# Rope's cosine part written back into the projection's bank, the sine part added by one product

## The chip, the cores and the metric

The program runs on the 8 cores of one Trainium2 chip, every core with the same instructions and its own data, without exchange between cores. Cores 0 to 3 take four prompt sequences of 256 tokens each, cores 4 to 7 one sample of 1,024 tokens each. The metric is the device time of the slowest core, in microseconds (us), as the median of several runs.

## The reference

Two layers of a trunk, each with four token mixers in parallel on one modulated norm, an output projection, and a SwiGLU FFN; a final norm. The change touches the rotary embedding of the retention mixer's queries and keys. Cut to that:

```
h = _rms_norm(x, g_norm1) * (1.0 + sc1) + sh1
proj = h @ w_in
a, uv, p, r = jnp.split(proj, [2 * GROUP_W, 4 * GROUP_W, 5 * GROUP_W], axis=-1)
ya, yb, yc = conv(a), gated_mlp(uv), pool(p)
qf, kf, qb, kb, v, g = jnp.split(r, 6, axis=-1)
if rotate:      # the samples
    qf, kf, qb, kb = rope(qf), rope(kf), rope(qb), rope(kb)
# rope, for each half of the 64 channels of a head:
#   x1, x2 = halves;  [x1*cos - x2*sin, x1*sin + x2*cos]
o_f, s_f = scan(qf, kf, v, decay, s0);  o_b, s_b = the same, backwards
x = x + ga1 * (concat([ya, yb, yc, yd]) @ w_out)
```

The prompt cores run the same instructions with a cosine table of ones and a sine table of zeros.

## The kernel before

Activations lie transposed: channels on the 128 partitions, 1,024 tokens along the free dimension, worked in two halves of 512. The residual `xT` is float32, the normed input `hT` and the weights are bfloat16. Each engine has a program of its own, written out by hand in order; semaphores tie them. The eight banks of PSUM are four rings: `big` (banks 0 to 2), `duo` (3, 4), `turn` (5, 6) and `solo` (7). `Ring.take` on TensorE waits until the bank's previous content was read, by ScalarE (`by_act`) or VectorE (`by_dve`). Weights come in chunks of about 1 MB into four slots of `wring`; GpSimd issues a chunk's load once TensorE has read the chunk before it in that slot.

Each layer starts with the heads: 16 units, `UNITS` = (kind, head, half), halves outermost. Units 0 to 3 are the keys and 4 to 7 the queries of the first half, 8 to 15 the same of the second. Keys use the weight chunk `rk`, queries `rq`. The first load of `rq` is issued by GpSimd once x of the second half has arrived to a point, not after a matmul. For a unit

- TensorE projects (`pe_project`, L458): 8 matmuls of 128x512 into a bank of `big`.
- VectorE (`dve_heads`, L1127 and L1128) multiplies the bank by the cosine table and by the sine table, each into a bfloat16 tile of `raw`, which has two places per part.
- TensorE (`pe_rope`, L465 and L466) adds the two in a bank of `duo`: `raw`'s cosine part through the identity `ident`, its sine part through the permutation `Pm`. This comes behind the projection of the next unit.
- ScalarE (`act_heads`, L855) copies the bank to `QK`.

The norm of the second half of the tokens is made within the heads, from unit `H1_AT` on (3 in layer 0, 0 in layer 1): squares by ScalarE (`act_sq`, L811, in layer 0 eight of them in front of the copy of unit 3; in layer 1 they come earlier), pair sums by VectorE (`dve_pairs`, L1093), statistics by TensorE (`pe_stats`, L447, four matmuls into `solo`), the root by ScalarE (`act_rs`, L820 and L823), then for four units two `dve_scale` on VectorE (L1103) and two `act_shift` on ScalarE (L829) each. Unit 8 is the first that reads the second half of `hT`, piece by piece (`fine`).

After the heads TensorE projects the pool mixer in four projections through `big` (`pe_pool_proj`, into `p`), then the values (`pe_values`, L511), then the convolution, and so on. `pe_mod` (L439) computes modulation vectors at some points; its chunks are `ada`.

Of the kernel before, what the change touches and what calls it, by code (L numbers as in the profile page):

```python
# [8 lines left out]
BF16 = mybir.dt.bfloat16  # L9
ALU = mybir.AluOpType  # L10
AF = mybir.ActivationFunctionType
# [14 lines left out]
H1_AT = (3, 0)  # L26
# [206 lines left out]
def _emit(counts, final):  # L233
# [12 lines left out]
    with contextlib.ExitStack() as st:  # L246
# [56 lines left out]
        Sb = A.alloc(BF16, [128, 8, 4, 64])  # L303
        raw = A.alloc(BF16, [128, 2, 2, 512])
        pA = A.alloc(F32, [128, 4, 272])
# [29 lines left out]

        raw_w = raw.rearrange("p a b c -> p (a b c)")
        sigt = raw_w.bitcast(F32).rearrange("p (a b) -> p a b", a=2)
# [16 lines left out]
        o_mean_ring = (solo, big)  # L354
        o_var_ring = (big, solo)

        sp_in = Sig(prog, "sp_in", 16)
# [34 lines left out]
        mod_done = Sig(prog, "mod_done")  # L392
        hbd_zero = Sig(prog, "hbd_zero")
        qd_done = Sig(prog, "qd_done")
        s_scaled = Sig(prog, "s_scaled")
# [23 lines left out]
        def state_before(i):  # L419
# [3 lines left out]
            return Sbuf[:, 1 + i // 2 % 2, :] if i % 2 else kept[:, i // 2 - 1, :]  # L423

        def step_done(l, i):

            return (turn.by_dve.sem, turn.by_dve.at('U', l, i // 2)) if i % 2 else (s_step.sem, s_step.at(l, i))
# [21 lines left out]

        def pe_project(e, wv_kt, l, w, half, *key, fine=False):  # L450

            pst = big.take(e, *key)
# [6 lines left out]
            ins.then_inc(big.full.mark(*key), 1)  # L459

        def pe_rope(e, l, u):
            s, h, half = UNITS[u]
            e.wait_ge(big.by_dve.sem, big.by_dve.at('qk', l, s, h, half))
            ps2 = duo.take(e, 'rope', l, u)
            e.matmul(ps2[:], lhsT=ident, rhs=raw[:, 0, u % 2, :], start=True, stop=False)  # L465
            e.matmul(ps2[:], lhsT=Pm, rhs=raw[:, 1, u % 2, :], start=False, stop=True).then_inc(duo.full.mark('rope', l, u), 1)  # L466

        def pe_heads(e, l):

            for u, (s, h, half) in enumerate(UNITS):  # L470
                name = ('rk', l) if s == 0 else ('rq', l)
                if half == 0 and h == 0:
                    e.wait_ge(*w_here(name))
                wv = wview(name)
                pe_project(e, lambda kt: wv[:, kt, h, :], l, 0, half, 'qk', l, s, h, half, fine=(s == 0 and h == 0))
                if u == 0:
                    e.wait_ge(rope_in.sem, rope_in.at())
                if u > 0:
                    pe_rope(e, l, u - 1)
                if u == H1_AT[l]:  # L480
                    pe_stats(e, l, 0, 1)
                if l == 0 and u in (10, 13):
                    pe_mod(e, l, 4 + (u - 10) // 3)

        def pe_pool_proj(e, l):
# [3 lines left out]
            for ti in range(2):  # L489
                for half in range(2):  # L490
                    pe_project(e, lambda kt: wv[:, kt, ti * 128:(ti + 1) * 128], l, 0, half, 'p', l, ti, half)
                    if (ti, half) == (0, 0):
                        pe_rope(e, l, 15)

        def pe_key_transpose(e, l, h):
            if h == 0:
                e.wait_ge(duo.by_act.sem, duo.by_act.at('rope', l, 15))
                e.wait_ge(sb_in.sem, sb_in.at())
# [348 lines left out]
        def act_heads(e, l):  # L847
            for u, (s, h, half) in enumerate(UNITS):
                if u == H1_AT[l]:
# [3 lines left out]
                    act_rs(e, l, 0, 1)  # L853
                e.wait_ge(duo.full.sem, duo.full.at('rope', l, u))
                e.activation(out=QK[:, s, h, HS[half]], in_=duo.of('rope', l, u)[:], func=AF.Copy).then_inc(  # L855
                    duo.by_act.mark('rope', l, u), 1)
                if H1_AT[l] <= u < H1_AT[l] + 4:
                    for kt in (2 * (u - H1_AT[l]), 2 * (u - H1_AT[l]) + 1):
                        act_shift(e, l, 0, 1, kt)

        def act_pool_values(e, l):
# [520 lines left out]
        def chunk_read(name):  # L1382

            kind, l = name[0], name[1]
            if kind == 'ada':
# [4 lines left out]
                    'ffi': lambda: ('Up', l, 2 * name[2] + 1, 1), 'ffo': lambda: ('ffo', l) + name[2:]}[kind]()  # L1390
            return big.full.sem, big.full.at(*last)

# [274 lines left out]
```

## Time and profile before

| | |
|---|---|
| median of 3 runs | 854.17 us (854.07 to 856.15) |
| span of the profiled execution, core 3 | 849.7 us |
| spans of the 8 cores | 843.0 to 849.7 us; cores 1, 3, 5, 7 at 849.3 to 849.7 |
| TensorE busy | 773.5 us, 91% |
| VectorE busy | 343.9 us, 40% |
| ScalarE busy | 311.0 us, 37% |
| chain that ended last | TensorE 82%, DMA 7%, VectorE 3%, issue 3%, ScalarE 3% |

The span is from the first to the last instruction of the slowest core in one profiled execution; the runs' times have 4.5 us more around it. Busy shares are means over stages that have different limits. The heads take 52.3 to about 101.5 us in layer 0 and 453.5 to 492.7 in layer 1. Matmuls are pipelined, so a group's length is up to a matmul's latency longer than the distance to the next start; distances between starts are what counts.

### The profile page before, as it was taken

The numbers are of one execution on the slowest core, as the hardware profiler recorded it, in microseconds if no ns is written. First come the engines' busy times: TensorE is split into PE (matmuls) and PEld (weight loads), VectorE is DVE, ScalarE is ACT, GpSimd is POOL, SyncE is SP. The second block draws the span as 40 slices with busy tenths as digits, with TensorE's granted clock in tenths as the row PEclk, the third lists the DMA queues.
The fourth block names the chain that finished last, engine by engine and source line by source line (L and its number), as shares of the span: only waits on it lengthen the run. The fifth ranks groups of instructions, "written<-read, shape, count | busy, mean of one in ns | idle before, by whom it ended". The sixth has DMA issues, their size and how long they took to land.

```text
span 849.7 us, 14200 instructions; the slowest of 8 cores (843.0 to 849.7 us)
## 1 busy us (share of the span) xinstructions
PE 773.5 (91%) x5184; PEld 358.3 (42%) x5184; DVE 343.9 (40%) x577; ACT 311.0 (37%) x529; POOL 111.2 (13%) x140
## 2 busy tenths in 40 slices
PE   1158999889999999999999999989999999999994
PEld 0023445534444444444444444544444444444441
DVE  3256465766722222231146646675641111211143
ACT  3236345666911111131134336587831111111211
POOL 1010170410110101101110052310110000001110
PEclk9998999999999999999999999999999999999998
DMA  7999595786849998569999263676549353329993
GB/s 183 154 228 154 81 159 116 131 140 130 128 81 150 160 160 140 92 116 140 152 148 154 39 116 62 122 132 111 78 85 178 60 97 58 61 42 153 152 197 133
DMA packets 33538, 105.68 MB, mean 124 GB/s; under 512 B 2240, under 2 KB 2752, under 8 KB 33216
## 3 DMA queue, kind: packets, MB, share of 16 engines
q0 software_dynamic: 27712, 92.22, 66.0%
q1 hardware_dynamic: 5760, 12.55, 4.3%
q8 instruction: 45, 0.74, 0.3%
q14 instruction: 21, 0.17, 0.1%
HBM read 191.72 MB, written 5.24 MB: 232 GB/s over the span
## 4 chain that ended last, share of the span: by engine, by line
PE 82%; DMA 7%; DVE 3%; issue 3%; ACT 3%; POOL 1%; SPq 0%; DVEq 0%; ACTq 0%; POOLq 0%
PE ps L458 48%; PE ps L772 18%; PE ps L737 5%; DMA wring<-w_rk 4%; PE ps L511 3%; DMA xT_sb<-xT 2%; DMA wring<-w_ada 1%; PE ps L584 1%; PE ps L439 1%; PE ps L465 1%; PE ps L466 1%; PE ps L447 1%; DVE ntmp L1103 1%; ACT sqb L811 1%; DVE xT_sb L1109 1%
## 5 line engine op out<-in xcount | busy, mean ns | idle before, releaser
L458 PE MATMUL ps<-hT,wring 128*128 128x512 bf16 x1984 | 447.2, 382 | 9.4 <-DMA wring<-w_rk 7.5
L458 PEld LDWEIGHTS ps<-hT,wring 128*128 128x128 bf16 x1984 | 192.3, 98 | 246.0 <-issue 22.5
L772 PE MATMUL ps<-arena,wring 128*128 128x512 bf16 x704 | 152.6, 379 | 0.0
L1324 DVE TENSOR_TENSOR arena<-ps,arena 128x512 bf16<-128x512 f32 x88 | 60.8, 691 | 226.5 <-PE ps L458 223.6
L1032 ACT ACTIVATE arena<-ps 128x512 f32<-128x512 f32 x88 | 52.6, 597 | 232.2 <-PE ps L458 232.2
L772 PEld LDWEIGHTS ps<-arena,wring 128*128 128x128 bf16 x704 | 68.9, 98 | 83.0
L1315 DVE SCALAR_TENSOR_TENSOR xT_sb<-ps,mod,xT_sb 128x512 f32<-128x512 f32 x64 | 48.0, 750 | 129.6 <-PE ps L772 109.9
L811 ACT ACTIVATE sqb<-xT_sb 128x512 bf16<-128x512 f32 x80 | 47.1, 622 | 119.3 <-DVE xT_sb L1315 110.1
L737 PE MATMUL ps<-yTm,wring 128*128 128x512 bf16 x256 | 57.9, 379 | 1.1 <-ACT yTm L970 0.9
L439 PE MATMUL ps<-wring,silu_c 128*32 128x128 bf16 x768 | 16.9, 235 | 42.7 <-DMA wring<-w_ada 39.5
L829 ACT ACTIVATE hT<-ntmp,mod 128x512 bf16<-128x512 f32 x64 | 43.0, 712 | 30.5 <-DVE ntmp L1103 30.1
L1399 POOL DMA_DIRECT2D wring<-w_ffi x22 | 15.7, 714 | 277.9 <-PE ps L439 210.3
L1103 DVE SCALAR_TENSOR_TENSOR ntmp<-xT_sb,modA,rs_n 128x512 f32<-128x512 f32 x64 | 44.6, 746 | 7.2 <-ACT rs_n L823 7.2
L1399 POOL DMA_DIRECT2D wring<-w_ffo x32 | 22.9, 715 | 175.8 <-PE ps L772 98.6
L737 PEld LDWEIGHTS ps<-yTm,wring 128*128 128x128 bf16 x256 | 24.7, 97 | 31.2 <-issue 1.7
L855 ACT ACTIVATE arena<-ps 128x512 bf16<-128x512 f32 x32 | 19.1, 597 | 50.4 <-PE ps L466 50.4
L439 PEld LDWEIGHTS ps<-wring,silu_c 128*32 128x32 bf16 x768 | 12.5, 103 | 50.5 <-issue 50.3
L1127 DVE TENSOR_TENSOR arena<-ps,arena 128x512 bf16<-128x512 f32 x32 | 22.1, 690 | 25.2 <-PE ps L458 25.1
L511 PE MATMUL ps<-wring,hT 128*128 128x512 bf16 x128 | 29.3, 379 | 0.1
L1399 POOL DMA_DIRECT2D wring<-w_ada x24 | 17.3, 723 | 87.7 <-PE ps L458 33.5
L1255 DVE TENSOR_TENSOR arena<-ps,dmaskT 128x512 bf16<-128x512 f32 x32 | 20.6, 685 | 13.2 <-PE ps L567 13.1
L1093 DVE TENSOR_TENSOR sqb<-sqb 128x512 bf16<-128x512 bf16 x40 | 16.1, 420 | 19.6 <-ACT sqb L811 19.6
(136 smaller groups left out, 539.3 us busy)
## 6 DMA issues: line engine op xcount, KB each, us to landing
wring<-w_ada POOLq DMA_DIRECT2D x24, 1024.0 KB, 15.5
wring<-w_ffi POOLq DMA_DIRECT2D x22, 1024.0 KB, 10.7
wring<-w_ffo POOLq DMA_DIRECT2D x32, 704.0 KB, 8.6
wring<-w_dg POOLq DMA_DIRECT2D x4, 1088.0 KB, 13.9
xT_sb<-xT SPq DMA_DIRECT2D x16, 256.0 KB, 10.5
wring<-w_wo POOLq DMA_DIRECT2D x4, 1024.0 KB, 10.5
yT<-xT_sb SPq DMA_DIRECT2D x16, 256.0 KB, 4.1
wring<-w_rk POOLq DMA_DIRECT2D x2, 1024.0 KB, 20.9
```

The lines of the kernel that those rows point to most:

```text
L439: ins = e.matmul(prow[g * 32:(g + 1) * 32, 0:128].rearrange("p (q j) -> p q j", q=4), lhsT=silu_c[:, kt, :], rhs=wv[:, kt, :, g, :], start ...
L458: ins = e.matmul(pst[:], lhsT=wv_kt(kt), rhs=hT[:, kt, HS[half]], start=(kt == 0), stop=(kt == 7))
L511: ins = e.matmul(pst[:], lhsT=hT[:, kt, c * 128:(c + 1) * 128], rhs=wv[:, kt, :], start=(kt == 0), stop=(kt == 7))
L737: ins = e.matmul(pst[:], lhsT=wv[ct // 4][:, kt, (ct % 4) * 128:(ct % 4 + 1) * 128], rhs=yT[:, kt, HS[half]], start=(kt == 0), stop=(kt == 7))
L772: ins = e.matmul(pst[:], lhsT=wv[:, j, :], rhs=act[:, j, HS[half]], start=(j == 0), stop=(j == 21))
L811: e.activation(out=sqb[:, kt, :], in_=xT[:, kt, HS[half]], func=AF.Square).then_inc(sq_done.mark(l, w, half, kt), 1)
L829: e.activation(out=hT[:, kt, HS[half]], in_=ntmp[:, kt % 4, :], func=AF.Identity, bias=mod_l[l][:, 24 * w + kt:24 * w + kt + 1], scale=1.0 ...
L1032: e.activation(out=sgt[:, n % 2, :], in_=big.of('G', l, j, half)[:], func=AF.Silu).then_inc(big.by_act.mark('G', l, j, half), 1)
L1103: e.scalar_tensor_tensor(out=ntmp[:, kt % 4, :], in0=xT[:, kt, HS[half]], scalar=modA_l[l][:, 8 * w + kt:8 * w + kt + 1], in1=rs_n[:, half ...
L1315: e.scalar_tensor_tensor(out=xT[:, ct, HS[half]], in0=pst[:], scalar=mod_l[l][:, gate + ct:gate + ct + 1], in1=xT[:, ct, HS[half]], op0=AL ...
L1324: e.tensor_tensor(out=act[:, j, HS[half]], in0=big.of('Up', l, j, half)[:], in1=sgt[:, n % 2, :], op=ALU.mult).then_inc(big.by_dve.mark('U ...
L1399: e.dma_start(out=wring[:, slot_of[i], 0:n], in_=d_w[name[0]][_chunk_row(name)], max_dma_last_dim=8192).then_inc(slot_in[slot_of[i]].mark( ...
```

## The change

The cosine part no longer goes through `raw` and a second bank. VectorE writes it in float32 into the projection's own bank, in place, after it has put the sine part into `raw`. One matmul with `Pm` adds the sine part onto that bank (`start=False`). ScalarE copies from there. The 16 units rotate over five banks: three units in `big`, two in `turn`, and so on. `raw` has four places instead of two. `pe_rope` of a unit comes behind the projection of the unit after next, the last two behind the first two pool projections. `pe_stats` moves behind the unit after `H1_AT`. ScalarE's shifts now stand ahead of the unit's copy. VectorE waits for the rotary product of four units ago before it fills `raw`.

```
-        raw = A.alloc(BF16, [128, 2, 2, 512])
+        raw = A.alloc(BF16, [128, 4, 512])
...
+        qk_ring = [(big, big, big, turn, turn)[u % 5] for u in range(16)]
...
         def pe_rope(e, l, u):
             s, h, half = UNITS[u]
-            e.wait_ge(big.by_dve.sem, big.by_dve.at('qk', l, s, h, half))
-            ps2 = duo.take(e, 'rope', l, u)
-            e.matmul(ps2[:], lhsT=ident, rhs=raw[:, 0, u % 2, :], start=True, stop=False)
-            e.matmul(ps2[:], lhsT=Pm, rhs=raw[:, 1, u % 2, :], start=False, stop=True).then_inc(duo.full.mark('rope', l, u), 1)
+            e.wait_ge(qk_rot.sem, qk_rot.at(l, u))
+            e.matmul(qk_ring[u].of('qk', l, s, h, half)[:], lhsT=Pm, rhs=raw[:, u % 4, :], start=False, stop=True,
+                     skip_group_check=True).then_inc(rope_done.mark(l, u), 1)
...
-                if u > 0:
-                    pe_rope(e, l, u - 1)
-                if u == H1_AT[l]:
+                if u > 1:
+                    pe_rope(e, l, u - 2)
+                if u == H1_AT[l] + 1:
                     pe_stats(e, l, 0, 1)
...
-                    if (ti, half) == (0, 0):
-                        pe_rope(e, l, 15)
+                    if ti == 0:
+                        pe_rope(e, l, 14 + half)
...
-                e.wait_ge(duo.full.sem, duo.full.at('rope', l, u))
-                e.activation(out=QK[:, s, h, HS[half]], in_=duo.of('rope', l, u)[:], func=AF.Copy).then_inc(
-                    duo.by_act.mark('rope', l, u), 1)
                 if H1_AT[l] <= u < H1_AT[l] + 4:
                     for kt in (2 * (u - H1_AT[l]), 2 * (u - H1_AT[l]) + 1):
                         act_shift(e, l, 0, 1, kt)
+                e.wait_ge(rope_done.sem, rope_done.at(l, u))
+                e.activation(out=QK[:, s, h, HS[half]], in_=qk_ring[u].of('qk', l, s, h, half)[:], func=AF.Copy).then_inc(
+                    qk_ring[u].by_act.mark('qk', l, s, h, half), 1)
...
-                pst = big.of('qk', l, s, h, half)
-                e.wait_ge(big.full.sem, big.full.at('qk', l, s, h, half))
-                e.tensor_tensor(out=raw[:, 0, u % 2, :], in0=pst[:], in1=cosT[:, HS[half]], op=ALU.mult)
-                e.tensor_tensor(out=raw[:, 1, u % 2, :], in0=pst[:], in1=sinP[:, HS[half]], op=ALU.mult).then_inc(
-                    big.by_dve.mark('qk', l, s, h, half), 1)
+                pst = qk_ring[u].of('qk', l, s, h, half)
+                e.wait_ge(qk_ring[u].full.sem, qk_ring[u].full.at('qk', l, s, h, half))
+                if u >= 4:
+                    e.wait_ge(rope_done.sem, rope_done.at(l, u - 4))
+                e.tensor_tensor(out=raw[:, u % 4, :], in0=pst[:], in1=sinP[:, HS[half]], op=ALU.mult)
+                e.tensor_tensor(out=pst[:], in0=pst[:], in1=cosT[:, HS[half]], op=ALU.mult).then_inc(qk_rot.mark(l, u), 1)
```

TensorE's order at the start of layer 0's heads, units 0 to 4, before (`ps0` to `ps7` are the banks, `spbf_sb` holds `ident` and `Pm`, L447 are the statistics, each x8 is one unit's projection):

```order
L458 MATMUL ps0<-hT,wring 128x512 x8
L458 MATMUL ps1<-hT,wring 128x512 x8
L465 MATMUL ps3<-arena,spbf_sb 128x512
L466 MATMUL ps3<-arena,spbf_sb 128x512
L458 MATMUL ps2<-hT,wring 128x512 x8
L465 MATMUL ps4<-arena,spbf_sb 128x512
L466 MATMUL ps4<-arena,spbf_sb 128x512
L458 MATMUL ps0<-hT,wring 128x512 x8
L465 MATMUL ps3<-arena,spbf_sb 128x512
L466 MATMUL ps3<-arena,spbf_sb 128x512
L447 MATMUL ps7<-sqb,ones_bf 128x512 x4
L458 MATMUL ps1<-hT,wring 128x512 x8
```

And in the changed kernel, the same place (L466 the projection, L472 the rotary product, L455 the statistics):

```order
L466 MATMUL ps0<-hT,wring 128x512 x8
L466 MATMUL ps1<-hT,wring 128x512 x8
L466 MATMUL ps2<-hT,wring 128x512 x8
L472 MATMUL ps0<-arena,spbf_sb 128x512
L466 MATMUL ps5<-hT,wring 128x512 x8
L472 MATMUL ps1<-arena,spbf_sb 128x512
L466 MATMUL ps6<-hT,wring 128x512 x8
L472 MATMUL ps2<-arena,spbf_sb 128x512
L455 MATMUL ps7<-sqb,ones_bf 128x512 x4
```

The rotary product of unit 2 and the statistics stood ahead of unit 4's projection and now stand behind it.

ScalarE's order at the same place is unchanged in kind: three copies, then the squares (L818), table, roots, and only then shifts and copies, here in the changed kernel (L865 is the copy of a unit):

```order
L865 ACTIVATE arena<-ps0 128x512
L865 ACTIVATE arena<-ps1 128x512
L865 ACTIVATE arena<-ps2 128x512
L818 ACTIVATE sqb<-xT_sb 128x512 x8
L822 ACTIVATE tab_w<-ones_bf 128x1
L827 ACTIVATE rs_n<-ps7 128x512
L830 ACTIVATE rs_n<-rs_n 128x512
L836 ACTIVATE hT<-ntmp,mod0 128x512 x2
L865 ACTIVATE arena<-ps5 128x512
```

Before, the last two rows stood the other way round, the copy of unit 3 ahead of two shifts.

TensorE's order at the end of the heads in the changed kernel, from unit 14 to the third pool projection:

```order
L466 MATMUL ps6<-hT,wring 128x512 x8
L472 MATMUL ps2<-arena,spbf_sb 128x512
L466 MATMUL ps0<-hT,wring 128x512 x8
L472 MATMUL ps5<-arena,spbf_sb 128x512
L466 MATMUL ps1<-hT,wring 128x512 x8
L472 MATMUL ps6<-arena,spbf_sb 128x512
L466 MATMUL ps2<-hT,wring 128x512 x8
```

Unit 14 is in bank 6 and unit 15 in bank 0. The pool projections follow in banks 1, 2 and 0; the third takes the bank of unit 15, whose rotary product comes behind the second one.

## Rows read from the trace of the kernel before

**Rows 1.** Timeline, TensorE, core 3, heads of layer 0: start, length, engine, line, operation

```profile
58.04 0.38 PE L466 MATMUL ps<-arena,spbf_sb 128*128 128x512 bf16 x1
58.26 1.89 PE L458 MATMUL ps<-hT,wring 128*128 128x512 bf16 x8
60.42 1.89 PE L458 MATMUL ps<-hT,wring 128*128 128x512 bf16 x8
62.15 0.38 PE L465 MATMUL ps<-arena,spbf_sb 128*128 128x512 bf16 x1
...
68.26 0.59 PE L447 MATMUL ps<-sqb,ones_bf 128*128 128x512 bf16 x1 [0.46 <-DVE sqb L1093]
68.85 3.57 PE L458 MATMUL ps<-hT,wring 128*128 128x512 bf16 x8
...
82.19 0.38 PE L458 MATMUL ps<-hT,wring 128*128 128x512 bf16 x1 [0.23 <-ACT hT L829]
82.43 0.38 PE L465 MATMUL ps<-arena,spbf_sb 128*128 128x512 bf16 x1
```

**Rows 2.** Timeline, ScalarE, core 3, the same stretch

```profile
58.52 0.60 ACT L855 ACTIVATE arena<-ps 128x512 bf16<-128x512 f32 x1 [6.70 <-PE ps L466]
...
62.84 0.60 ACT L855 ACTIVATE arena<-ps 128x512 bf16<-128x512 f32 x1 [1.56 <-PE ps L466]
63.33 4.25 ACT L811 ACTIVATE sqb<-xT_sb 128x512 bf16<-128x512 f32 x8
...
68.94 0.60 ACT L820 ACTIVATE rs_n<-ps 128x512 f32<-128x512 f32 x1 [1.26 <-PE ps L447]
...
80.73 1.32 ACT L829 ACTIVATE hT<-ntmp,mod 128x512 bf16<-128x512 f32 x2
```

**Rows 3.** Timeline, GpSimd, core 3, issue of the query weights

```profile
57.53 0.72 POOL L1399 DMA_DIRECT2D wring<-w_rq  x1 [35.42 <-DMA xT_sb<-xT]
```

**Rows 4.** DMA view, core 3, issues from 56 to 60 us: KB, us to landing

```profile
wring<-w_rq POOLq DMA_DIRECT2D x1, 1024.0 KB, 11.0
```

**Rows 5.** Timeline, TensorE, core 7, unit 4 of layer 0

```profile
68.84 3.57 PE L458 MATMUL ps<-hT,wring 128*128 128x512 bf16 x8 [0.73 <-DMA wring<-w_rq]
```

**Rows 6.** Timeline, VectorE, core 3, second half's scalings and two rotary waits, layer 0

```profile
70.43 1.41 DVE L1103 SCALAR_TENSOR_TENSOR ntmp<-xT_sb,modA,rs_n 128x512 f32<-128x512 f32 x2 [2.32 <-ACT rs_n L823]
72.53 0.69 DVE L1127 TENSOR_TENSOR arena<-ps,arena 128x512 bf16<-128x512 f32 x1 [0.68 <-PE ps L458]
...
75.33 0.69 DVE L1127 TENSOR_TENSOR arena<-ps,arena 128x512 bf16<-128x512 f32 x1 [0.19 <-PE ps L458]
```

**Rows 7.** Windows view, core 3: stretch, busy of each engine, PEclk, DMA share, GB/s

```profile
68.85:72.20 3.35, 3.35 (x8) 1.14 (x9) 1.41 (x2) 1.23 (x2) 0.00 (x0) 0.50 1.06 150
```

**Rows 8.** Timeline, TensorE, core 3, heads of layer 1

```profile
455.20 1.12 PE L447 MATMUL ps<-sqb,ones_bf 128*128 128x512 bf16 x4
456.18 1.89 PE L458 MATMUL ps<-hT,wring 128*128 128x512 bf16 x8
...
460.77 0.38 PE L465 MATMUL ps<-arena,spbf_sb 128*128 128x512 bf16 x1 [0.55 <-DVE arena L1128]
...
473.08 1.89 PE L458 MATMUL ps<-hT,wring 128*128 128x512 bf16 x8
```

**Rows 9.** Timeline, VectorE, core 3, heads of layer 1

```profile
457.91 1.41 DVE L1103 SCALAR_TENSOR_TENSOR ntmp<-xT_sb,modA,rs_n 128x512 f32<-128x512 f32 x2 [0.70 <-ACT rs_n L823]
459.24 0.68 DVE L1127 TENSOR_TENSOR arena<-ps,arena 128x512 bf16<-128x512 f32 x1
...
460.44 1.41 DVE L1103 SCALAR_TENSOR_TENSOR ntmp<-xT_sb,modA,rs_n 128x512 f32<-128x512 f32 x2
```

**Rows 10.** Groups by line, core 3, 52 to 107 us: busy, mean ns, idle before

```profile
L1128 DVE TENSOR_TENSOR arena<-ps,arena 128x512 bf16<-128x512 f32 x16 | 10.9, 680 | 0.0
...
L1093 DVE TENSOR_TENSOR sqb<-sqb 128x512 bf16<-128x512 bf16 x4 | 1.7, 426 | 2.7 <-ACT sqb L811 2.7
```

**Rows 11.** Timeline, GpSimd, core 3, issue of the value weights

```profile
95.60 0.70 POOL L1399 DMA_DIRECT2D wring<-w_vv  x1 [6.56 <-PE ps L439]
```

**Rows 12.** Timeline, TensorE, core 3, first product of the values

```profile
106.93 1.89 PE L511 MATMUL ps<-wring,hT 128*128 128x512 bf16 x8
```

More of the change, by code:

```diff
@@ L334, in _emit @@
         s_gmlp = A.alloc(F32, [128, 2, 1024])
-        raw_w = raw.rearrange("p a b c -> p (a b c)")
+        raw_w = raw.rearrange("p a b -> p (a b)")
         sigt = raw_w.bitcast(F32).rearrange("p (a b) -> p a b", a=2)
@@ L393, in _emit @@
         hbd_zero = Sig(prog, "hbd_zero")
+        qk_rot = Sig(prog, "qk_rot")
+        rope_done = Sig(prog, "rope_done")
         qd_done = Sig(prog, "qd_done")
@@ L423, in state_before, with qk_copied @@
             return Sbuf[:, 1 + i // 2 % 2, :] if i % 2 else kept[:, i // 2 - 1, :]
+        def qk_copied(l, u):
+            return qk_ring[u].by_act.sem, qk_ring[u].by_act.at('qk', l, *UNITS[u])
         def step_done(l, i):
@@ L448, in pe_stats, with pe_project @@
             ins.then_inc(solo.full.mark('stats', l, w, half), 1)
-        def pe_project(e, wv_kt, l, w, half, *key, fine=False):
-            pst = big.take(e, *key)
+        def pe_project(e, wv_kt, l, w, half, *key, fine=False, ring=big):
+            pst = ring.take(e, *key)
             if not fine:
@@ L458, in pe_project @@
                 ins = e.matmul(pst[:], lhsT=wv_kt(kt), rhs=hT[:, kt, HS[half]], start=(kt == 0), stop=(kt == 7))
-            ins.then_inc(big.full.mark(*key), 1)
+            ins.then_inc(ring.full.mark(*key), 1)
         def pe_rope(e, l, u):
             s, h, half = UNITS[u]
-            e.wait_ge(big.by_dve.sem, big.by_dve.at('qk', l, s, h, half))
-            ps2 = duo.take(e, 'rope', l, u)
-            e.matmul(ps2[:], lhsT=ident, rhs=raw[:, 0, u % 2, :], start=True, stop=False)
-            e.matmul(ps2[:], lhsT=Pm, rhs=raw[:, 1, u % 2, :], start=False, stop=True).then_inc(duo.full.mark('rope', l, u), 1)
+            e.wait_ge(qk_rot.sem, qk_rot.at(l, u))
+            e.matmul(qk_ring[u].of('qk', l, s, h, half)[:], lhsT=Pm, rhs=raw[:, u % 4, :], start=False, stop=True,
+                     skip_group_check=True).then_inc(rope_done.mark(l, u), 1)
         def pe_heads(e, l):
@@ L474, in pe_heads @@
                 wv = wview(name)
-                pe_project(e, lambda kt: wv[:, kt, h, :], l, 0, half, 'qk', l, s, h, half, fine=(s == 0 and h == 0))
+                pe_project(e, lambda kt: wv[:, kt, h, :], l, 0, half, 'qk', l, s, h, half, fine=(s == 0 and h == 0), ring=qk_ring[u])
                 if u == 0:
                     e.wait_ge(rope_in.sem, rope_in.at())
-                if u > 0:
-                    pe_rope(e, l, u - 1)
-                if u == H1_AT[l]:
+                if u > 1:
+                    pe_rope(e, l, u - 2)
+                if u == H1_AT[l] + 1:
                     pe_stats(e, l, 0, 1)
@@ L491, in pe_pool_proj @@
                     pe_project(e, lambda kt: wv[:, kt, ti * 128:(ti + 1) * 128], l, 0, half, 'p', l, ti, half)
-                    if (ti, half) == (0, 0):
-                        pe_rope(e, l, 15)
+                    if ti == 0:
+                        pe_rope(e, l, 14 + half)
         def pe_key_transpose(e, l, h):
             if h == 0:
-                e.wait_ge(duo.by_act.sem, duo.by_act.at('rope', l, 15))
+                e.wait_ge(*qk_copied(l, 15))
                 e.wait_ge(sb_in.sem, sb_in.at())
@@ L1390, in chunk_read @@
                     'ffi': lambda: ('Up', l, 2 * name[2] + 1, 1), 'ffo': lambda: ('ffo', l) + name[2:]}[kind]()
-            return big.full.sem, big.full.at(*last)
+            ring = qk_ring[UNITS.index(last[2:])] if last[0] == 'qk' else big
+            return ring.full.sem, ring.full.at(*last)
         def pool_load(e, i):
```

## The prediction

> **What bounds the kernel now.** I read three views in this order. The chain that ended last says that TensorE's matmuls carry 82% of the span, and the table of the profile that TensorE is busy for 91% of it, so a matmul that goes should be time that goes, except where TensorE waits. So the second view is TensorE in order of time over the sixteen rotary units of each layer, and the third is what ScalarE, VectorE and the weight queue do in the same stretch. In layer 0 the units are not TensorE-bound throughout: units 0 to 3 are projected by 62.15 us, then TensorE waits for the sums of squares of the second half, which end at 68.84 [rows 1]; ScalarE makes those squares from 63.33, right behind its copy of unit 2 at 62.84 [rows 2]. Unit 4, the first with the query weights, starts at 68.85. Unit 8, the first on the second half, then waits for that half's shifts and gets its last product at 82.19; the next product is at 82.43 [rows 1]. After it TensorE runs without a gap to the values.
>
> **What is removed.** One identity product per unit, 32 in all. Two products in a row start 0.216 us apart (58.04 to 58.26 [rows 1]; ten take the 2.16 us from 58.26 to 60.42). 32 x 0.216 = 6.9 us, if TensorE is never waiting. But it waits twice, and there it is the other chain that counts.
>
> **Layer 0, units 0 to 8.** The change lets a unit's rotary product follow two units later. The product of unit 2 now stands behind the projection of unit 4, and the statistics behind that. Two engines work in program order, so this couples two things that were apart:
> - TensorE has units 0 and 1 done at 57.83 (58.04 less 0.22). Unit 2 (8 x 0.216 = 1.73), product 0, unit 3, product 1 end at 61.7. Unit 4 needs the query weights. Their load is issued at 57.53 [rows 3] and takes 11.0 us to land [rows 4], at 68.53. That is no slack of the old order: unit 4 started at 68.85 [rows 1], and on core 7 the profile names this load as what the same unit waited for, until 68.84 [rows 5]. So unit 4 starts at 68.85 still, and the product of unit 2 comes after it.
> - Unit 4 runs at the lower of the two clock levels, granted 0.50 [rows 7]: 8 products in 3.37 us, to 72.22. The copy of unit 2 starts 0.48 us after its product at full clock (58.04 to 58.52, [rows 1, 2]), some 0.73 at half: 72.95 instead of 62.84, later by 10.1 us.
> - ScalarE's eight squares stand behind that copy, then VectorE's pair sums, TensorE's statistics, the roots, the scaling of the half. Nothing in that chain is changed, so all moves by 10.1: the statistics end at 78.9, the roots start at 79.05 (before 68.94 [rows 2]), the first scaling at 80.53 (before 70.43 [rows 6]).
> - In the old trace VectorE then lost 0.68 and 0.19 us waiting for units 4 and 5 [rows 6]; unit 4 is now long there, and unit 5 in time, so 0.87 comes back. The old copy of unit 6 stood ahead of the last two shifts (80.73, [rows 2]); the new order takes that away, but VectorE's last scaling ends only near 89.6, and the last shift near 90.3. Unit 8 ends near 90.5 instead of 82.43: **+8.1 us**. TensorE's own work, units 5 to 7, ends near 86.5 and hides under this, 3.4 us at half clock for unit 5 included.
>
> **Layer 0, unit 9 to the values.** From the end of unit 8 TensorE is the bound. Before, rotary work of units 7 to 15 was left, 9 x 0.431 = 3.88; now the products of units 6 to 15, 10 x 0.216 = 2.16: **-1.7 us**. Added is one wait: the third pool projection takes the bank of unit 15, whose rotary product is the instruction just ahead. Product to copy 0.48, copy 0.60 (both [rows 1, 2]), copy to product 0.14 (two shifts from 80.73 lasting 1.32, then 82.19 [rows 1, 2]), less the 0.22 that the product takes anyway: **+1.0 us**. This price is certain to a few tenths, since all three pieces are rows. The value weights are issued at 95.60 after a matmul that moves too [rows 11], and were landed when TensorE came at 106.93 [rows 12]; the way from that matmul to the values stays about as long (11.9 before, 12.2 now), so no new wait there. Layer 0 in sum: 8.1 - 1.7 + 1.0 = **+7.4**.
>
> **Layer 1.** The query weights are there, and squares and pair sums come before the units. The statistics move from behind unit 0 to behind unit 1: their last product starts at 457.57, before at 455.96 (0.22 ahead of 456.18 [rows 8]), so the scalings start 1.6 later, 459.5 against 457.91 [rows 9]. VectorE takes 1.33 for two scalings and 1.20 for two rotary products (457.91, 459.24, 460.44 [rows 9]) and is the bound for four units in both orders. Before, TensorE waited for it inside each unit (0.55 at 460.77 [rows 8], four times, 1.2 together). Now it has one unit more in hand: working it through with the same durations, product 4 starts at 469.9 with unit 6 done, and unit 8 ends at 473.85; before it started at 473.08 and ended at 474.8 [rows 8]. That is -1.0; then -1.7 and +1.0 as in layer 0: **-1.7 us**.
>
> **The write-back.** VectorE's second product now writes float32 into the bank that it reads. No row shows a VectorE write into a bank. The nearest rows by bytes and form are the old second product, 680 ns [rows 10], and scalings of 750 ns with a float32 output (two in 1.41, spacing 0.7 [rows 6]); at the other end is the bfloat16 pair sum without a bank, 426 [rows 10]. On the path it stands three times in layer 0 and four times in layer 1. 7 x (426 - 680) = -1.8 and 7 x (750 - 680) = +0.5. I take 680, as read bank, element count and operation are the same, so 0.
>
> One rule speaks against this edit. Perfetto Trace Analysis in the Trainium skill, section Optimizing Scalar/DVE Operations, puts the access overhead of VectorE at about 60 ns for SBUF and 125 for PSUM; if the write side paid that difference, an estimate by this page is 7 x 0.065 = +0.5 us, and the sum would be 6.2 instead of 5.7. No row of the trace decides it.
>
> **The sum.** +7.4 - 1.7 + 0 = +5.7 us. Everything after the heads is released by TensorE or by loads that TensorE's reads release, so I let it pass to the end. The profiled execution spans 849.7, to become 855.4. The median of the runs is 854.17, that is 4.5 above the span; with the same 4.5 the forecast is **859.9 us**, 0.7% slower. A measurement of this kernel can tell about 0.3% (2.6 us) from no change.
>
> **Rivals.**
> - *All of the saving shows.* Five banks and a lag of two units keep TensorE fed and the squares aren't held up: -6.9 less the waits of 2.0 gives 849.3, and 847.3 if those are hidden. For it: no gap after unit 8 in either layer [rows 1, 8]. Against: the query weights would have to be there by 61.7, and rows 3 to 5 put them at 68.5 on two cores. Chance 3%. The same Trace Analysis page, section Optimizing Tensor Performance, asks for independent groups to rotate through different banks, which is this rival's reason.
> - *The load is in time, or a later wait swallows the delay.* If unit 4 could start at 61.7, its product 2 would come 1.2 late instead of 10.1, layer 0 would end at -0.3 and the whole at -2.0: 852.2. Or a later load wait gives back some of the 7.4. Those waits begin at matmuls that move too. Chance 5%, within 0.3%.
> - *The clock takes part.* After statistics, unit 4 ran 3.4 us at half clock [rows 7]. Now there are two idle stretches, ahead of unit 4 and ahead of unit 5. If units 5 to 8 all ran at half clock, units 5 to 7 with products would take 11.6 from 78.9, to 90.5, and unit 8 another 3.4, to 93.9: +3.4 more, 863.3. It decides once units 5 to 7 take over 9 us. Against: the clock was back in full by the unit after unit 4. Chance 8%.
> - *The write-back is costlier* than any row near it, say double: seven times 0.68 is +4.8, 864.7. Chance 3%.
>
> **How the numbers follow.** The forecast and its near neighbours keep 81%: write-back -1.8 to +0.5, the wait of 1.0 a few tenths either way, and the pass to the end, hence 857.5 to 861.5. Half of the clock rival belongs in as well. The range of 8 in 10 is 857.0 to 863.0. Faster by over 0.3% holds the first rival, 3%; within 0.3% the second and the lowest edge of the forecast, 5%; slower the rest, 92%.
>
> **What would show it.** In the changed profile: unit 4 of layer 0 starting near 68.85 after some 7 us of wait for the query weights; ScalarE's squares near 73.4 instead of 63.3; a second wait of TensorE for pair sums, ending near 78.9; unit 8 ending near 90.5; two waits of about 1.0 of the third pool projection for ScalarE; VectorE's write-back at 680 ns; layer 1 shorter by 1.7. I am wrong if the squares start before 68, if unit 8 ends before 85, or if the write-back takes over 0.9 us.

## The result, and the profile after

| | before | after |
|---|---|---|
| median of the runs of the comparison, us | 854.73 (from 854.07 to 856.15) | 864.25 (lowest 862.93) |
| ratio, 95% interval | | 1.0111 (1.0094 to 1.0127) |
| spans of the 8 cores, profiled execution | 843.0 to 849.7 | 847.1 to 862.9 |
| slowest core | 3 | 2 |

The change costs 9.5 us, 1.1%. Forecast were 5.7 us more and 859.9 us in all, in a range that ended at 863.0. The direction was right, the size was not, and the time lies outside the range. In some executions the cores of one die ran at a lower granted clock throughout and took longer, 964.25 us in one of the four of the changed kernel; the medians in this document count them, which moves those shown by at most 0.8 us, and the ratios leave them out. The longest spans of the two profiled executions differ by 13.2 us, more than the medians: that of before was a quick one.

Where the time went is read best by stretches: in the timeline of TensorE, the first product of the heads, of the values, of the output projection and of the FFN mark them. The means over the eight cores, in us:

| stretch | before | after | difference | forecast |
|---|---|---|---|---|
| start to heads of layer 0 | 50.7 | 51.3 | +0.6 | 0 |
| heads of layer 0 | 54.3 | 61.4 | +7.1 | +7.4 |
| values to output projection, layer 0 | 78.7 | 79.1 | +0.4 | 0 |
| heads of layer 1 | 44.2 | 42.6 | -1.6 | -1.7 |
| values to output projection, layer 1 | 76.0 | 78.9 | +2.9 | 0 |
| all that is left | 542.5 | 542.7 | +0.2 | 0 |

So the heads, to which the whole working of the prediction went, came out within 0.3 us. What was let pass, "everything after the heads", did not pass.

**The heads of layer 0.** TensorE in order of time, changed kernel, core 2 (L466 is the projection, L472 the rotary product, L455 the statistics):

```profile
53.42 6.83 PE L466 MATMUL ps<-hT,wring 128*128 128x512 bf16 x24 [8.89 <-DMA wring<-w_rk]
...
69.26 3.57 PE L466 MATMUL ps<-hT,wring 128*128 128x512 bf16 x8 [6.85 <-DMA wring<-w_rq]
72.62 0.63 PE L472 MATMUL ps<-arena,spbf_sb 128*128 128x512 bf16 x1
...
78.78 0.58 PE L455 MATMUL ps<-sqb,ones_bf 128*128 128x512 bf16 x1 [0.46 <-DVE sqb L1100]
79.16 3.62 PE L466 MATMUL ps<-hT,wring 128*128 128x512 bf16 x8
...
90.22 0.38 PE L466 MATMUL ps<-hT,wring 128*128 128x512 bf16 x1 [1.48 <-ACT hT L836]
...
90.88 0.38 PE L466 MATMUL ps<-hT,wring 128*128 128x512 bf16 x1 [0.28 <-ACT hT L836]
91.10 0.38 PE L472 MATMUL ps<-arena,spbf_sb 128*128 128x512 bf16 x1
```

The wait for the query weights, 6.85 us, is where the forecast put it, and unit 4 starts at 69.26 (68.85 in [rows 1]). The product of unit 2 stands behind it, at 72.62, where its pair began at 62.15 before [rows 1], and everything that hung on it moves along. ScalarE, same core, first the copy of unit 2, then the squares and the first root:

```profile
73.36 0.60 ACT L865 ACTIVATE arena<-ps 128x512 bf16<-128x512 f32 x1 [10.25 <-PE ps L472]
73.85 4.25 ACT L818 ACTIVATE sqb<-xT_sb 128x512 bf16<-128x512 f32 x8
...
79.46 0.60 ACT L827 ACTIVATE rs_n<-ps 128x512 f32<-128x512 f32 x1 [1.26 <-PE ps L455]
```

Before, the squares began at 63.33 [rows 2]; here ScalarE stood idle for 10.25 us ahead of a copy, with squares in its queue that needed nothing of it. VectorE scales the second half from 80.94 on, where it began at 70.43 [rows 6]:

```profile
80.94 1.41 DVE L1110 SCALAR_TENSOR_TENSOR ntmp<-xT_sb,modA,rs_n 128x512 f32<-128x512 f32 x2 [2.32 <-ACT rs_n L830]
```

Unit 8 ends at 91.10 instead of 82.43 [rows 1], with heads that began 1.1 us later.

**The wait for the bank.** The third pool projection of each layer, TensorE, core 2:

```profile
111.23 1.02 PE L466 MATMUL ps<-hT,wring 128*128 128x512 bf16 x4 [0.94 <-ACT arena L865]
...
502.20 2.10 PE L466 MATMUL ps<-hT,wring 128*128 128x512 bf16 x9 [0.94 <-ACT arena L865]
```

Two times 0.94 us were read, 1.0 forecast.

**The write-back.** All 32 instructions of VectorE that write into the bank (shortest, median and longest, in ns, ahead of the first semicolon):

```profile
L1137 DVE TENSOR_TENSOR ps<-ps,arena x32: 689/690/699, 57.5 to 497.9; 128x512 f32<-128x512 f32 x32
```

690 ns stand against the 680 of the write into SBUF [rows 10]. The rule weighed in the prediction, from Perfetto Trace Analysis in the Trainium skill, section Optimizing Scalar/DVE Operations, would have made it some 745, an estimate by that page; the trace shows 10 ns more, not 65.

**The clock.** Two windows of core 2, unit 5 and what follows it to unit 8 (columns as in [rows 7]):

```profile
79.10:82.50 3.40, 3.40 (x9) 1.18 (x8) 1.55 (x3) 1.93 (x4) 0.00 (x0) 0.50 1.02 198
82.50:91.00 8.50, 6.73 (x28) 2.71 (x27) 8.50 (x14) 6.40 (x11) 0.00 (x0) 0.92 0.22 45
```

Unit 5 ran at the lower level (0.50, 1.2 GHz), and after it the granted clock was mostly back (0.92). VectorE is busy through all 8.50 us of the second window, so it, not the clock, set the end of unit 8.

**The convolution of layer 1.** Here are the microseconds that nothing in the forecast stood for. TensorE, core 2, where the taps of layer 1 (L591) are nearly done:

```profile
548.27 0.62 PE L591 MATMUL ps<-arena,wring 128*32 128x256 bf16 x14
550.04 1.74 PE L591 MATMUL ps<-arena,wring 128*32 128x256 bf16 x54 [1.15 <-issue]
...
553.62 0.63 PE L591 MATMUL ps<-arena,wring 128*32 128x256 bf16 x15
558.50 1.22 PE L591 MATMUL ps<-arena,wring 128*32 128x256 bf16 x17 [4.25 <-issue]
```

The same place before, core 3, where the taps are L584:

```profile
539.79 2.08 PE L584 MATMUL ps<-arena,wring 128*32 128x256 bf16 x68
...
542.25 1.18 PE L584 MATMUL ps<-arena,wring 128*32 128x256 bf16 x36
...
543.83 1.08 PE L584 MATMUL ps<-arena,wring 128*32 128x256 bf16 x32
```

A run of 68 products is broken after 14, and one of 32 after 15. The gaps, 1.15 and 4.25 us, are put down to "issue": no semaphore, no operand, no bank. On this core they make 5.4 us, and the stretch from the values to the output projection took 81.8 us, against 76.7 on the slowest core before. It is not this core alone. On every core of the changed kernel TensorE stops ahead of the last 17 of the layer's 272 tap products, for 1.35 us (core 7) to 4.25 (core 2); before, no core has a gap put down to issue between the taps of layer 1.

What arrives in such a gap shows in the DMA view of a window inside the second one, 555 to 556 us:

```profile
DMA packets 48, 0.21 MB, mean 209 GB/s; under 512 B 0, under 2 KB 0, under 8 KB 47
...
q0 software_dynamic: 47, 0.19, 98.0%
q8 instruction: 1, 0.02, 6.5%
```

47 packets are data. The 48th is of the queue that carries instructions. The data are a load that GpSimd had issued 7 us earlier (GpSimd's timeline):

```profile
547.90 0.72 POOL L1408 DMA_DIRECT2D wring<-w_ada  x1 [8.12 <-PE ps L591]
```

Over the whole run the page of the changed kernel has this line of the queue (packets, MB, share):

```profile
q8 instruction: 44, 0.72, 0.3%
```

0.72 MB in 44 packets is 16 KB each. The Trainium skill, Advanced Engine Details and Errata, section ISA Cache, gives a line of the instruction cache as 16 KB or 256 instructions, and the trace agrees: counted along TensorE's own instructions (weight loads, matmuls and waits), the three longest gaps without a releaser on core 2 end at numbers 7355, 7611 and 7867, which are 256 apart, all in the convolution of layer 1; three packets of this queue fall into that stretch. On the eight cores the matmuls go on 2.3 to 2.6 us after the last of these packets starts, while that packet starts from 0.9 us before TensorE runs dry (core 7, the shortest gap) to 1.65 us after it (core 2, the longest). So how long the gap is depends on how late its packet starts. Where 48 instructions fewer stand in each layer's heads (16 weight loads, 16 matmuls, 16 waits), the edges of these blocks fall on other work in all that follows. Before, on core 3, only two such gaps lasted over 0.6 us, 0.83 in the taps of layer 0 and one behind the taps of layer 1, at number 8379, the same position in a block. TensorE, core 3:

```profile
560.49 0.27 PE L607 MATMUL ps<-arena 128*64 128x128 bf16 x3 [1.18 <-issue]
```

That is a reading of two traces. Whether it is the cause had to be tried.

### The profile page after: what moved, and what is told of

It is laid out like the page before. It is cut to its first block, busy times and chain, and to the rows that moved or that the text cites. A ratio compares the mean times of both kernels' runs of the same rounds, so it can differ in the third digit from the quotient of the medians.

```text
span 862.9 us, 14128 instructions; the slowest of 8 cores (847.1 to 862.9 us)
## 1 busy us (share of the span) xinstructions
PE 770.3 (89%) x5152; PEld 356.5 (41%) x5152; DVE 344.2 (40%) x577; ACT 311.8 (36%) x529; POOL 111.2 (13%) x140
## 4 chain that ended last, share of the span: by engine, by line
PE 77%; DMA 10%; DVE 4%; issue 4%; ACT 3%; POOL 1%; SPq 1%; DVEq 0%; ACTq 0%; POOLq 0%
PE ps L466 45%; PE ps L779 18%; DMA wring<-w_ada 4%; PE ps L744 4%; PE ps L518 3%; DMA xT_sb<-xT 3%; PE ps L591 1%; DVE ntmp L1110 1%; DMA wring<-w_ffi 1%; DMA wring<-w_rq 1%; PE ps L447 1%; PE ps L472 1%; PE ps L455 1%; ACT sqb L818 1%; DVE xT_sb L1116 1%
## 5 line engine op out<-in xcount | busy, mean ns | idle before, releaser
L466 PE MATMUL ps<-hT,wring 128*128 128x512 bf16 x1984 | 450.1, 384 | 20.4 <-DMA wring<-w_rk 8.9
L466 PEld LDWEIGHTS ps<-hT,wring 128*128 128x128 bf16 x1984 | 192.6, 99 | 258.9 <-issue 37.7
L818 ACT ACTIVATE sqb<-xT_sb 128x512 bf16<-128x512 f32 x80 | 47.1, 622 | 119.4 <-DVE xT_sb L1323 110.1
L447 PE MATMUL ps<-wring,silu_c 128*32 128x128 bf16 x768 | 17.4, 239 | 44.0 <-DMA wring<-w_ada 42.0
L865 ACT ACTIVATE arena<-ps 128x512 bf16<-128x512 f32 x32 | 19.0, 594 | 50.4 <-PE ps L472 50.2
L447 PEld LDWEIGHTS ps<-wring,silu_c 128*32 128x32 bf16 x768 | 12.8, 105 | 51.8 <-issue 51.7
```

Source lines behind the costliest of these rows:

```text
L447: ins = e.matmul(prow[g * 32:(g + 1) * 32, 0:128].rearrange("p (q j) -> p q j", q=4), lhsT=silu_c[:, kt, :], rhs=wv[:, kt, :, g, :], start ...
L818: e.activation(out=sqb[:, kt, :], in_=xT[:, kt, HS[half]], func=AF.Square).then_inc(sq_done.mark(l, w, half, kt), 1)
```

## The experiments

Two theories were to be told apart for each half of the loss. For the heads of layer 0: the copy of unit 2, stuck behind the query weights, holds up the squares (the prediction's), or the heads are longer for some cost of the new products and the write-back. For the rest: the edges of the instruction blocks, or a later load that the longer heads push into the convolution. All kernels that follow are the changed one unless it is said otherwise.

**Order alone, `k1_order`.** In layer 0 the rotary products of units 1 and 2 and the statistics stand ahead of unit 4's projection again; everything else stays as changed.

```
-                if u > 1:
-                    pe_rope(e, l, u - 2)
-                if u == H1_AT[l] + 1:
+                for done in (([0] if u == 2 else [1, 2] if u == 3 else [] if u < 5 else [u - 2]) if l == 0 else [u - 2] if u > 1 else []):
+                    pe_rope(e, l, done)
+                if u == (3, 1)[l]:
                     pe_stats(e, l, 0, 1)
```

> The changed kernel (864.3 us) with one thing put back: in layer 0 the rotary products of units 1 and 2 and the statistics stand ahead of unit 4's projection; unit 4 has none behind it. As many instructions on every engine as in the changed kernel. Theory A (the layer 0 loss is the coupling of ScalarE's squares to the query weights): unit 4 still starts near 68.85, the squares near 63.3, heads of layer 0 take about 53.5 instead of 61 to 62.5 on the slow cores, so the time falls by 7 to 9 to 855.5 to 857. Rival B (the loss is the lag of two units or the five banks as such, or two cold stretches of the clock): the heads keep at least 4 of the 7 us, time above 860.

Measured: 850.94 us against 853.94, ratio 0.9977 (0.9962 to 0.9993). The heads of layer 0 took 51.7 to 52.9 us on the eight cores, mean 52.4, instead of 61.4. ScalarE and TensorE, core 2:

```profile
61.70 4.25 ACT L818 ACTIVATE sqb<-xT_sb 128x512 bf16<-128x512 f32 x8
```

```profile
63.52 0.38 PE L455 MATMUL ps<-sqb,ones_bf 128*128 128x512 bf16 x1 [2.67 <-DVE sqb L1100]
...
67.81 5.67 PE L466 MATMUL ps<-hT,wring 128*128 128x512 bf16 x15 [0.59 <-DMA wring<-w_rq]
...
80.17 0.38 PE L466 MATMUL ps<-hT,wring 128*128 128x512 bf16 x1 [0.28 <-ACT hT L836]
80.38 0.38 PE L472 MATMUL ps<-arena,spbf_sb 128*128 128x512 bf16 x1
```

The squares start at 61.70, and unit 8 ends at 80.38, 10.7 us sooner than in the changed kernel, 1.6 of it because the heads of this core began at 51.8 instead of 53.42. The same wait for the query weights is still there and costs 0.59 us beyond what TensorE had to do. The write-back and the single products are all in this kernel, and its heads are 2.0 us shorter than before's: the loss in layer 0 is order, not work. The time came out some 5 us below what was expected. The heads explain 9.0 of the 13.3 us to the changed kernel's 864.25; the stretches from the values to the output projection were 1.1 and 0.6 us shorter and the heads began 0.6 earlier in the mean, and what is left is not explained.

**Half of it, `k7_rope_only`.** The same edit, but the statistics stay behind unit 4's projection, as the change has them.

```
-                if u == (3, 1)[l]:
+                if u == H1_AT[l] + 1:
                     pe_stats(e, l, 0, 1)
```

> Between the changed kernel and k1: in layer 0 the rotary products of units 1 and 2 stand ahead of unit 4's projection, the statistics stay behind it. Splits the layer 0 loss. Theory A in detail: the squares start at 63.3 again, but TensorE takes the finished pair sums only behind unit 4, near 72.2 and at half clock, so the roots start about 5 us late instead of 10, unit 8 ends 4 us behind k1; heads of layer 0 at 56 to 57 against 52 to 53 in k1 and 60 to 64 in the changed kernel; time 4 above k1. If the statistics' place alone were the cause: as slow as the changed kernel. If the copy alone: as fast as k1.

Measured: 857.46 against 854.6, ratio 1.0046 (1.0029 to 1.0064). The heads of layer 0 took 56.4 us in the mean. TensorE, core 6:

```profile
68.55 3.57 PE L466 MATMUL ps<-hT,wring 128*128 128x512 bf16 x8 [7.06 <-DMA wring<-w_rq]
71.92 1.55 PE L455 MATMUL ps<-sqb,ones_bf 128*128 128x512 bf16 x4
...
84.99 0.38 PE L466 MATMUL ps<-hT,wring 128*128 128x512 bf16 x1 [0.29 <-ACT hT L836]
85.21 0.38 PE L472 MATMUL ps<-arena,spbf_sb 128*128 128x512 bf16 x1
```

The four statistics run without a wait for pair sums, which had long been done, and only start behind unit 4. So the two parts of the coupling are priced in this order: from the changed kernel to this one 5.0 us (61.4 to 56.4) for the squares that no longer wait for unit 2's copy, and from this one to `k1_order` 4.0 us (56.4 to 52.4) for the statistics. With the squares freed and the statistics still late, the kernel is slower than before.

**The instruction count put back, `k2_pad`.** The changed kernel, with three waits more on TensorE in each rotary step, on a semaphore that has long been reached. With them TensorE has 48 instructions more per layer, as many as before.

```
                 e.wait_ge(qk_rot.sem, qk_rot.at(l, u))
+                for _ in range(3):
+                    e.wait_ge(const_set.sem, const_set.at())
```

> The changed kernel with three redundant waits, on a semaphore long passed, ahead of each rotary product: 48 instructions more for TensorE per layer, which is what the change removed (16 weight loads, 16 matmuls, 16 waits). Everything behind the heads then stands at the same place in the 256-instruction blocks as in the kernel before. Theory C (TensorE starves for instructions inside the tap matmuls because the removed instructions moved the block edges there): attention stretch of layer 1 back from 77 to 82 us to 75.3 to 76.7, the gaps inside the taps of layer 1 gone, time 864.3 - 3.5 = about 860.5, which is what the prediction's sum gave. Rival D (those gaps come from when the weight loads fall, which is later in this kernel): unchanged at 863 to 865.

Only one time of it can be compared, 859.77 us, so there is no ratio with an interval. Its profile: heads of layer 0 61.9 in the mean, as in the changed kernel, values to output projection in layer 1 75.5 to 77.9, against 76.9 to 81.8.

**The kernel before with the count of the changed one, `k3_before_pad`.** 160 waits on TensorE ahead of the layers, in the kernel before. 160 more and 96 less are the same place in a block of 256.

```
+            for _ in range(160):
+                e.wait_ge(const_set.sem, const_set.at())
             for l in range(DEPTH):
```

> The kernel before with 160 redundant waits on TensorE ahead of the heads of layer 0, in time in which it waits for weights. 160 is -96 modulo 256, so from the end of layer 1's heads on the block edges fall where they fall in the changed kernel. Nothing else differs. Theory C: gaps inside the taps of layer 1 appear in the kernel before, of 2 to 4 us, and the time rises from 854.7 to 857 to 859. Rival D: stays within 0.3% of 854.7.

Measured: 863.3 against 853.94, ratio 1.0111 (1.0093 to 1.0129), several us more than expected. It says little by itself, for the waits were not hidden. TensorE, core 3, the first projections of the heads:

```profile
61.41 6.38 PE L458 MATMUL ps<-hT,wring 128*128 128x512 bf16 x16 [16.95 <-issue]
```

I had taken it that the waits would be gone through while TensorE waits for its first weights. They take 16.95 us here, an estimate of 106 ns for each, and the heads begin at 58.0 to 61.5 us, in the mean 9.3 later than before. (The expectation of `k6_before_pad_ffn` speaks of 8.5.) The convolution stretch of layer 1 did grow, to 76.4 to 79.9 us from 75.3 to 76.7. The edit was made again in a better place.

**The same, placed where TensorE has slack, `k6_before_pad_ffn`.** The kernel before, 160 such waits spread over the FFN of layer 0: three ahead of each step of its first part and two ahead of each of the first 14 groups of its second.

```
             for n, (j, half) in enumerate(FFN_ORDER):
+                for _ in range(3 if l == 0 else 0):
+                    e.wait_ge(const_set.sem, const_set.at())
...
                 for ct in range(8):
+                    for _ in range(2 if l == 0 and 8 * half + ct < 14 else 0):
+                        e.wait_ge(const_set.sem, const_set.at())
```

> The kernel before with the 160 redundant waits of TensorE spread over the FFN of layer 0, two or three ahead of a group of matmuls, where its own queue is ahead of the array and should hide them; k3 had them in one place, where they cost 8.5 us by themselves. Layer 0 is as before up to the FFN, and from there on the block edges stand 96 instructions earlier relative to the code, as in the changed kernel. Theory C: gaps inside the taps of layer 1 of 2 to 4 us, attention stretch of layer 1 from 76 to 78 to 80, time 1 to 4 above the kernel before. Rival D: attention stretch stays at 75.3 to 76.7 and the time within 1 us.

Beside it, on the same chip, stood `k2b_pad`, which is `k2_pad` again, and `after_again`, the changed kernel again, all three against the kernel before at 856.51 us.

> The changed kernel with 48 redundant waits per layer on TensorE, once more, since its first timing gave one undisturbed run (859.8). Theory C: median near 860 and attention stretch of layer 1 at 75.5 to 78; rival D: median 863 to 865.

> The changed kernel as it is, on the same chip as the others. Heads of layer 0 at 60 to 63.5 us, of layer 1 at 42.6, attention stretch of layer 1 at 77 to 82; 863 to 865.

| | us | ratio to before (95%) | values to output projection, layer 1, 8 cores: mean, longest |
|---|---|---|---|
| before (stretches from the profile above) | 856.51 | 1 | 76.0, 76.7 |
| before + 160 waits (`k6_before_pad_ffn`) | 860.68 | 1.0046 (1.0010 to 1.0082) | 79.3, 83.2 |
| changed (`after_again`) | 868.33 | 1.0143 (1.0121 to 1.0166) | 79.0, 83.5 |
| changed + 96 waits (`k2b_pad`) | 862.46 | 1.0078 (1.0058 to 1.0099) | 77.0, 78.3 |

Ninety-six instructions more make the changed kernel 5.9 us faster. That is the price on the slowest core: the spans of the eight cores fell by 2.4 us in the mean, 2.0 of it in this stretch. On this chip the change costs 11.8 us, where it cost 9.5 in the first comparison. TensorE in `k2b_pad`, core 2, with the runs of 68 and 36 whole again (a run of 32 follows at 554.36):

```profile
550.32 2.08 PE L593 MATMUL ps<-arena,wring 128*32 128x256 bf16 x68
...
552.79 1.18 PE L593 MATMUL ps<-arena,wring 128*32 128x256 bf16 x36
```

And the kernel before, which contains nothing of the change, breaks at the very same products as the changed one once the count is the same, after 14 of 68 and after 15 of 32. TensorE in `k6_before_pad_ffn`, core 3:

```profile
546.83 1.74 PE L584 MATMUL ps<-arena,wring 128*32 128x256 bf16 x54 [1.15 <-issue]
...
550.40 0.63 PE L584 MATMUL ps<-arena,wring 128*32 128x256 bf16 x15
554.18 1.22 PE L584 MATMUL ps<-arena,wring 128*32 128x256 bf16 x17 [3.16 <-issue]
```

The rival falls with this: the heads of this kernel take 54.4 us, as before's, so nothing pushed a load into the convolution. Of its 4.2 us some 1.1 are the waits themselves, read from layer 0's output projection and the first part of its FFN (191.5 instead of 190.4 us). And `k2b_pad`, whose heads are as long as the changed kernel's (62.1 and 62.2 us), loses its convolution gaps all the same. Over all the runs of this document the division is clean. In the eight kernels whose blocks stand as in the changed one (its two runs, `k1_order`, `k3_before_pad`, `k5_order_pool`, `k5b_order_pool`, `k6_before_pad_ffn`, `k7_rope_only`) the longest gap between the taps of layer 1 lies ahead of the same product, the 256th, on all 64 cores, 0.26 to 4.29 us long. In the five whose blocks stand as before (`before`, `k2_pad`, `k2b_pad`, `k4_all`, `k4b_all`) no gap between these taps that is put down to issue is over 0.28 us, on 40 cores.

**The bank wait of the pool, `k5_order_pool`.** `k1_order`, with the rotary products of units 14 and 15 both behind the first pool projection, so that the copy of unit 15 has a projection to hide under.

```
-                if ti == 0:
-                    pe_rope(e, l, 14 + half)
+                if (ti, half) == (0, 0):
+                    pe_rope(e, l, 14)
+                    pe_rope(e, l, 15)
```

> k1 (850.9) with the rotary products of units 14 and 15 both behind the first pool projection, no redundant waits. By the wait of 0.94 us per layer in the changed kernel's trace this takes 1.9 us off: 849.0. Heads stretch of layer 1 from 42.6 to 41.7. If the wait only moves to the second pool projection or the values, it stays at 850.9.

Measured: 852.13 against 856.51, ratio 0.9963 (0.9946 to 0.9981). The heads of layer 1 went from 42.6 to 41.5 us (means), so the 0.94 is gone, and 0.2 more; those of layer 0 from 52.4 to 51.9. The 849.0 that was expected was not reached: the chip is another, with before at 856.51 instead of 853.94, and by the ratios the step from `k1_order` is 1.2 us, with overlapping intervals. Measured again on another chip as `k5b_order_pool`: 852.67 against 854.6, ratio 0.9980 (0.9964 to 0.9996).

> k5 once more, beside k4b: the same order without redundant waits. Attention stretch of layer 1 from 77 up to 83 on the slowest core; 0.2 to 0.4% under the kernel before. If it is level with k4b, the block edges are not worth anything once the order is mended.

**All three together, `k4_all`.** `k5_order_pool` with the three waits per rotary step.

> The changed kernel with the order of k1, the waits of k2, and the rotary products of units 14 and 15 both behind the first pool projection, so that the copy of unit 15 is done when the third takes its bank. If the four terms add: 864.3 - 8 (order) - 3.5 (block edges) - 2 x 0.94 (bank wait) = 851, 0.4% under the kernel before. Should one of A or C be false it stays above 855.

Measured: 848.37 against 853.94, ratio 0.9946 (0.9924 to 0.9967), 2.6 us below what the four terms added up to, as `k1_order` had already been below. The same kernel again, as `k4b_all`, beside `k5b_order_pool` and `k7_rope_only`: 849.5 against 854.6, ratio 0.9940 (0.9924 to 0.9955).

> k4 once more, beside k5b. With the redundant waits the attention stretch of layer 1 is 76 to 78 on all cores; 0.4 to 0.6% under the kernel before, 2 to 3 us under k5b.

From `k5b_order_pool` to `k4b_all` only 96 waits were added: 3.2 us less. The longest stretch of values to output projection in layer 1 went from 82.8 to 77.1. This is the fastest version of all, 5.1 us under the kernel before: what the single rotary product can bring once it stands in the right place, with the instruction blocks where they were.

## Why the prediction was wrong, and where it was right

- **Layer 0, units 0 to 8** (+8.1): the mechanism was right, the size nearly. Each mark that it named came within 0.6 us: unit 4 at 69.26 for 68.85, squares 73.85 for 73.4, statistics done at 79.16 for 78.9, first scaling 80.94 for 80.53, unit 8 at 91.10 for 90.5. The heads began 1.1 us later on this core, which the wait for the query weights swallowed, so from their start to the end of unit 8 it is 7.6 us more (37.7 against 30.1), not 8.1. `k1_order` and `k7_rope_only` show the mechanism: with the order undone it is 9.0 us, which divide into 5.0 for the copy of unit 2 and 4.0 for the statistics.
- **Layer 0, unit 9 to the values** (-1.7), and **the wait for the bank** (+1.0): right. The wait is 0.94 in each layer, and from the end of unit 8 to the values it took 23.6 us on core 2 against 24.5 on core 3 before, 0.9 less for 0.7 forecast. `k5_order_pool` takes the wait away. The heads of layer 0 in sum grew by 7.1 us for 7.4 forecast.
- **Layer 1** (-1.7): right, -1.6 (the mean heads took 42.6 us against 44.2).
- **The write-back** (0): right, 690 ns for 680. The rival of a costly write-back fell.
- **A rival's sum**: with the load in time, layer 0 was put at -0.3. By the prediction's own terms, 8.1 less 8.9, less 1.7, plus 1.0, it is -1.5, or -0.6 if VectorE's 0.87 doesn't come back. The forecast doesn't hang on it.
- **The clock**: the second idle stretch did come, and unit 5 ran at the lower level. Unit 6 did so at most in part (2.28 us for 8 products that take 1.89 at the full level), unit 7 didn't, and VectorE was later than TensorE there, as the forecast had it.
- **"Everything after the heads ... so I let it pass to the end": this step failed.** I took it that a shift in the heads reaches the end unaltered, and asked of what follows only whether a load would be late. What the change does to the rest is not a shift in time but one in count: 96 instructions fewer on TensorE, so that the edges of its instruction blocks fall into the densest matmuls of the convolution of layer 1, beside a weight load that took 98.0% of the DMA engines' time in the window shown. Priced by the runs that is 5.9 us in the changed kernel (868.33 less 862.46), 3.2 with the order mended, and 4.2 less 1.1 in the kernel before. `k2b_pad`, the change without it, is 5.9 us slower than before; the sum of the prediction was 5.7. That the two agree to 0.2 is in part luck, as the time of the slowest core differs from chip to chip by more than that.
- **Which core ends last**: the gaps differ from core to core (the stretch took 76.9 to 81.8 us on the eight), and the time is that of the slowest. The mean of the cores lost 2.9 us there, core 2 lost 5.1 against the slowest core before. The prediction had no term for the spread at all.
- **The 4.5 us around the span** were not what lies around it. The runs have 1.5 to 1.6 us there (864.5 for a span of 862.9, 854.08 for one of 852.5). With 1.6 the profiled execution of before, at 849.7, took about 851.3, under the fastest of the timed ones (854.07). The error did no harm, as the difference was added to the median in the end.

What stays open: the stretch behind the values of layer 0 is 0.4 us longer in the mean but 2.4 longer on core 2 than on core 3 before; part of it is a longer wait for `ada` chunks (4.14 us for 2.71), and no run was made for it. Its mean lies between 78.0 and 79.7 us in all the runs here, so the 0.4 is within their scatter. The heads also start 0.6 us later in the mean, by the landing of the key weights; in `k6_before_pad_ffn`, which is the kernel before up to there, they start 2.1 later, so that is no effect of the change. And why the packet of a block starts in time on one core and 1.65 us after TensorE ran dry on another isn't settled: the gaps lie beside the load of `w_ada`, but no run took that load away.

## What to carry to other kernels

When an instruction moves behind one that waits for a load, follow what its result holds up on the *other* engines in program order: here a copy of 0.6 us stood ahead of eight squares, and a wait that cost at most 0.73 us before [rows 5] cost 9. Ask of every edit that changes how many instructions an engine has where the blocks of 256 will now end; a gap that the profile calls "issue", within a run of equal matmuls, is the sign, and a few waits that are already met, placed in slack, tell in one run what it costs. An edit that loses may still hold a gain: with the order and the count mended, this one is worth 0.6%.

## What of the hardware was not expected

- TensorE can starve for instructions amid matmuls whose operands are all there. The gaps, up to 4.25 us in the changed kernel, lie a multiple of 256 instructions apart, always at the same position in a block, and show where products are short and dense while a weight load runs. On core 2 its matmuls go on 2.2 to 2.6 us after the packet of 16 KB starts, in the short gap as in the long one.
- Waits that are already met aren't free on TensorE when they stand together: 160 in one place took 16.95 us, some 106 ns each, while 48 a layer spread over the rotary steps cost 0.3 us in the heads of layer 1 (42.9 for 42.6), and in those of layer 0 nothing that shows (62.1 for 62.2).
- VectorE writes float32 into the bank that it reads at the price of a bfloat16 tile in SBUF, 690 for 680 ns, and the product that follows adds onto what VectorE wrote there, in a bank that the projection had filled before.
